# One block of instructions from the mixing layer's input projection to the end of the kernel

**Trace summary.** The page is one execution under the profiler, slowest core; times in us unless marked ns, Lnnn a source line. Parts: engine busy times, 40 slices in busy tenths (PEclk is TensorE's granted clock), DMA queues, the critical chain, the costliest instruction groups (busy, mean ns, idle before and its releaser), DMA issues. The chain is left out here.

```text
span 1149.0 us, 16894 instructions; the slowest of 8 cores (1138.2 to 1149.0 us)
## 1 busy us (share of the span) xinstructions
PE 1053.2 (92%) x4875; PEld 851.8 (74%) x4875; DVE 798.3 (69%) x1086; ACT 506.6 (44%) x872; POOL 353.0 (31%) x297
## 2 busy tenths in 40 slices
PE   2799999999999999989999999999878999869896
PEld 2578788888888888867787887889755557757685
DVE  3676768686878687476678887522573558679997
ACT  0344323232323233232564364623555545568694
POOL 0012666565656566200230000000131312434352
PEclk9989999999999999999999999999978999979898
DMA  8913455545454545387998520423541004389990
GB/s 238 276 43 111 130 184 156 175 147 184 147 183 147 184 154 176 101 260 226 255 284 249 175 65 1 151 74 106 155 110 39 1 1 147 148 238 314 322 315 19
DMA packets 126549, 183.55 MB, mean 160 GB/s; under 512 B 13738, under 2 KB 68074, under 8 KB 126459
## 3 DMA queue, kind: packets, MB, share of 16 engines
q1 hardware_dynamic: 115228, 147.35, 41.5%
q0 software_dynamic: 11232, 35.13, 10.4%
HBM read 168.78 MB, written 12.59 MB: 158 GB/s over the span
## 5 line engine op out<-in xcount | busy, mean ns | idle before, releaser
L1243 DVE SCALAR_TENSOR_TENSOR late_part_late<-ada_rows,far_silu_c,late_part_late 128x1024 f32<-128x1024 f32 x56 | 98.4, 1757 | 51.4 <-DMA ada_rows<-in_w_ada 51.4
L534 ACT ACTIVATE ffn1A_t_hi<-ffn1A_t 128x512 fp32r<-128x512 f32 x80 | 48.3, 626 | 112.1 <-POOL ffn1A_t L526 96.6
L658 PE MATMUL ffn_banks<-ffn1S_s_hi,ffn1A_t_hi 128*128 128x512 f32 x240 | 93.8, 391 | 0.0
L658 PE MATMUL ffn_banks<-ffn1S_s_hi,ffn1A_t_lo 128*128 128x512 f32 x240 | 93.4, 389 | 0.0
L658 PE MATMUL ffn_banks<-ffn1S_s_lo,ffn1A_t_hi 128*128 128x512 f32 x240 | 93.4, 389 | 0.0
L554 DVE TENSOR_TENSOR ffn1A_t_lo<-ffn1A_t,ffn1A_t_hi 128x512 fp32r<-128x512 f32 x80 | 72.6, 928 | 9.2 <-ACT ffn1A_t_hi L534 9.2
L914 PE MATMUL ffn_banks<-ffn1B_d_hi 128*128 128x512 f32 x188 | 74.3, 395 | 3.5 <-DVE ffn1B_d_lo L892 3.2
L526 POOL TENSOR_TENSOR ffn1A_t<-ffn_raw_u,ffn_raw_g 128x512 f32<-128x512 f32 x20 | 27.0, 1352 | 153.1 <-DMA ffn_raw_u<-in_ffn_wu 146.2
L914 PE MATMUL ffn_banks<-ffn1B_d_lo,ffn1B_d_hi 128*128 128x512 f32 x188 | 73.9, 393 | 0.0
L914 PE MATMUL ffn_banks<-ffn1B_d_hi,ffn1B_d_lo 128*128 128x512 f32 x188 | 73.7, 392 | 0.0
L534 ACT ACTIVATE ffn1A_b_hi<-ffn_raw_g 128x512 fp32r<-128x512 f32 x40 | 25.0, 626 | 107.2 <-DMA ffn_raw_g<-in_ffn_wg 87.5
(11 more groups left out here) (473 smaller groups left out, 3085.3 us busy)
## 6 DMA issues: line engine op xcount, KB each, us to landing
ada_rows<-in_w_ada POOLq DMA_DIRECT2D x56, 512.0 KB, 4.7
ffn_raw_g<-in_ffn_wg SPq DMA_DIRECT2D x22, 512.0 KB, 5.3
ffn_raw_u<-in_ffn_wu SPq DMA_DIRECT2D x22, 512.0 KB
early_w<-in_w_ada SPq DMA_DIRECT2D x16, 512.0 KB, 10.3
over_late_slot<-in_ffn_wg SPq DMA_DIRECT2D x3, 2048.0 KB, 17.0
hidden<-ffn1A_c SPq DMA_DIRECT2D x22, 256.0 KB, 6.0
hidden<-ffn1A_u SPq DMA_DIRECT2D x22, 256.0 KB, 6.1
ffn1R_pair<-hidden POOLq DMA_DIRECT2D x22, 256.0 KB, 7.9
```

Source lines behind the costliest of these rows:

```text
L534: act.activation(self.b_hi[w][:, :], self.block_of(w), ACT.Copy).then_inc(self.rounded, 1)
L658: last = pe.matmul(out, b[w][:, cols], u[a][:, c, :], start=(not joins and c == 0 and m == 0), stop=(c == KC - 1 and m == 2), skip_group_c ...
L1243: dve.scalar_tensor_tensor(out=part_late[:, v, :], in0=ada[:, n % 2, :], scalar=silu_c[:, k:k + 1], in1=part_late[:, v, :], op0=ALU.mult, ...
```

**Old kernel.**

- time, median of 2 runs: 1153.17 us (1151.33 to 1155.01)
- the profiled execution: 1150.57 us, span of its slowest core 1149.0 us
- spans of the eight cores: 1138.2 to 1149.0 us
- mean granted TensorE clock of the cores: 0.964 to 0.973
- busy share of the span on core 0: PE 92%, VectorE 69%, ScalarE 44%, GpSimd 31%
- HBM: 168.78 MB read, 158 GB/s over the span

**Task.**

```python
x = layer_norm(ALPHA * x + 0.5 * (1 + g1) * swiglu(x * (1 + sc1) + sh1, ffn1_wg, ffn1_wu, ffn1_wd), ln_g[0], ln_b[0])
h = (x * (1 + sc2) + sh2) @ w_in
q, kc, vc, ks, vs, kw, vw, gate_logits, cq, ckv, k_rope = split(h)     # rope on q, kc, ks, kw, k_rope
# compress: windows of 32 tokens, stride 16
k_cmp = gelu((kc[windows] + pos_k).flat @ k_w1) @ k_w2                 # v_cmp likewise from vc
o_nsa = gate0 * attend(q, k_cmp, v_cmp) + gate1 * attend(q, ks, vs) + gate2 * attend_window(q, kw, vw)
o_mla = attend(rms_norm(cq) @ w_uq, rms_norm(ckv) @ w_ukv, k_rope)     # all causal
x = layer_norm(ALPHA * x + (1 + g2) * (concat(o_nsa, o_mla) @ w_out), ln_g[1], ln_b[1])
x = layer_norm(ALPHA * x + 0.5 * (1 + g3) * swiglu(x * (1 + sc3) + sh3, ffn2_wg, ffn2_wu, ffn2_wd), ln_g[2], ln_b[2])
```

**Patch.**

- **One block.** The stages `project_in`, `prepare`, attention and `finish` become one block of instructions; both barriers go, and each reader waits on the semaphores of what it reads. The semaphores of the first feed-forward layer are cleared by GpSimd while the projection has begun.
- **Compression inside the projection.** The columns of vc are projected with swapped operands, so that they come out transposed; kc is transposed after the second block of columns. The positions' part of the first compression product is summed apart on VectorE (`sum_w1`) and added by one matmul with ones, so that the array of blocks with positions added is not built. All of w1 (4.2 MB) is loaded ahead of the third block of w_in; before, its pieces were loaded between the blocks. Transposes and the queries' up-projection stand between the chunks of the last block of columns (kw, vw).
- **Masks.** Where a block is masked whole, a row of the mask (0 or -1e30) lies in the low keys' tile and is multiplied by a row of ones in the query tile; the mask product with the identity is left only for 128 columns (256 in the window branch) instead of all 1024 (640). The masked input blocks are zeros in place of the later tokens' values, and the tokens lie in another order of tiles in memory.
- **Split keys.** The high keys of the sparse heads are copied to the other half of the partitions by 8 DMA transfers, not by a second ScalarE activation; the low keys are written once.
- **End.** Six of the 16 chunks of the output projection are multiplied inside the last two large units of attention; the third slot of weights is loaded during attention; the last two down-projections are merged in the order TAIL_CHUNKS.
- **Deal.** Cores 0 to 7 take the output blocks 7, 1, 5, 3, 6, 0, 4, 2: cores 0 to 3 have 20 unmasked blocks in all, cores 4 to 7 have 16.

```diff
+OWN_BLOCKS = (7, 1, 5, 3, 6, 0, 4, 2)
...
 BLOCKS = ((COL_KC, 4 * GROUPS * HD, range(TT), "all", HA_KC), (COL_CKV, KV_RANK + ROPE_M, range(TT), "all", HA_CKV),
-          (COL_Q, HEADS * HD, (OWN,), "own", HO_Q), (COL_KW, 2 * GROUPS * HD, range(WINDOW_FIRST, TT), "all", HA_KW),
-          (COL_GATE, N_GATE + Q_RANK, (OWN,), "own", HO_GATE))
-
-AFTER_K, AFTER_Q, AFTER_KW = 1, 3, 4
+          (COL_Q, HEADS * HD, (OWN,), "own", HO_Q), (COL_GATE, N_GATE + Q_RANK, (OWN,), "own", HO_GATE),
+          (COL_KW, 2 * GROUPS * HD, range(WINDOW_FIRST, TT), "all", HA_KW))
+
+def slot_of(tile):
...
+        @block.gpsimd
+        def _(pool):
+            nc.clear_and_free_semaphores(old_signals)
+            pool.memset(x2[:, 2 * TOKEN_COLS:2 * TOKEN_COLS + 1], 0.0).then_inc(cleared, 1)
...
+            for piece in range(W1_PIECES):
+                load_w1(sp, piece)
+            for n in range(2, blocks):
+                load(n, range(DC))
+            for kv_ in range(2):
+                for twice in range(2):
+                    sp.dma_start(w2_sb[kv_][:, :, twice * HD:(twice + 1) * HD],
+                                 w2[kv_][0].rearrange("(m p) d -> p m d", p=P)).then_inc(w2_in, 16)
...
+            for item in keys:
+                here, there = cols_of(item)
+                released(sp, item)
+                for g in range(GROUPS):
+                    own, other = slice(g * HD, (g + 1) * HD), slice((1 - g) * HD, (2 - g) * HD)
+                    sp.dma_start(k_hi[other, g, item[1], there].bitcast(F32), k_hi[own, g, item[1], there].bitcast(F32)).then_inc(keys_in[item[1]], 16)
...
+            def sum_w1(kv_):
+
+                dve.wait_ge(w1_in[kv_], 16 * W1_PIECES // 2)
+                for a in range(CMP_PAIRS):
+                    w, p = w1_sb[:, kv_, a, :], pos_sb[:, kv_, a:a + 1]
+                    if a:
+                        dve.wait_ge(w1_summed, kv_ * CMP_PAIRS + a)
+                        one = dve.scalar_tensor_tensor(out=w1_sum[kv_], in0=w, scalar=p, in1=w1_sum[kv_], op0=ALU.mult, op1=ALU.add)
+                    else:
+                        one = dve.tensor_scalar(w1_sum[kv_], w, p, None, ALU.mult)
+                    one.then_inc(w1_summed, 1)
...
+            def values_turned(c, half):
+
+                item = ("x", 1, half)
+                if c == 0:
+                    vacated(pe, item)
+                for m, (u, which) in enumerate(((u_hi, 0), (u_hi, 1), (u_lo, 0))):
+                    last = pe.matmul(bank(item), place(which, 0, c)[:, BY_ROWS:BY_ROWS + P], u[:, c, half * HALF:(half + 1) * HALF],
+                                     start=(c == 0 and m == 0), stop=(c == DC - 1 and m == 2))
+                if c == DC - 1:
+                    last.then_inc(turned, 1)
+                return last
...
+            def compress(kv_):
+
+                at = bank(("cmp", kv_, 0))[:, 0:CMP_HIDDEN]
+                vacated(pe, ("cmp", kv_, 0))
+                for half in range(2):
+                    released(pe, ("x", kv_, half))
+                for a in range(CMP_PAIRS):
+                    first = kv_ * TOKEN_COLS + a % (CMP_PAIRS // 2) * P + a // (CMP_PAIRS // 2)
+                    pe.matmul(at, x2[:, first:first + P], w1_sb[:, kv_, a, :], start=(a == 0), stop=False)
+                pe.wait_ge(w1_summed, (kv_ + 1) * CMP_PAIRS)
+                pe.matmul(at, ones[:, :], w1_sum[kv_], start=False, stop=True).then_inc(products_done, 1)
...
+            for n in (2, 3):
                 for c in range(DC):
                     pe.wait_ge(split, n * DC + c + 1)
-                    last = rows(n, c, BLOCKS[n][2])
-                    if c < DC - 1:
-                        last.then_inc(used, 1)
+                    chunk(n, c, BLOCKS[n][2], True)
+            for kv_ in range(2):
+                pe.wait_ge(w1_in[kv_], 16 * W1_PIECES // 2)
+                compress(kv_)
+            pe.wait_ge(kv_scaled, 1)
+            for m in range(4):
+                turn_item(("kv", m // 2, m % 2))
+            is_roped(pe, "kr")
+            for part in range(2):
+                turn_item(("kr", 0, part))
+            pe.wait_ge(cq_scaled, 1)
+            turn_item(("cq", 0, 0))
+            is_roped(pe, "own")
+            turn_item(("own", 0, 0))
+            for c in range(DC):
+                pe.wait_ge(split, 4 * DC + c + 1)
+                chunk(4, c, BLOCKS[4][2], True)
+                if c < 2:
+                    turn_item(("key", 0, c))
+                elif c == 2:
+                    turn_item(("hid", 0, 0))
+                elif c == 3:
+                    pe.wait_ge(latent.uq_in, 16 * Q_CHUNKS)
+                    released(pe, ("cq", 0, 0))
+                    for e in range(2):
+                        item = ("up", 0, e)
+                        vacated(pe, item)
+                        for k in range(Q_CHUNKS):
+                            last = pe.matmul(bank(item)[:, 0:HALF_Q], q_lat[k], uq[k][:, e * HALF_Q:(e + 1) * HALF_Q],
+                                             start=(k == 0), stop=(k == Q_CHUNKS - 1))
+                        last.then_inc(products_done, 1)
+                elif c == 4:
+                    turn_item(("hid", 1, 0))
+                elif c == 6:
+                    is_roped(pe, "q")
+                    for part in range(2):
+                        turn_item(("q", 0, part))
+            pe.wait_ge(w2_in, 64)
+            vacated(pe, ("out", 0, 0))
...
+FIRST_HEADS, LAST_HEADS = (0, 1, 4, 5, 6, 7), (2, 3)
+OUT_CHUNKS = [(e, c) for some in (FIRST_HEADS, LAST_HEADS) for e in range(2) for c in some]
+OUT_HALF_DONE = (len(OUT_CHUNKS) - len(LAST_HEADS), len(OUT_CHUNKS))
+HEADS_OF = {c: n for n, pair in enumerate(((0, 1), (4, 5), (6, 7), (2, 3))) for c in pair}
+
+
+ROUND_AFTER = {("turn", 5, 4): (0,), ("turn", 5, 5): (1,), ("turn", 5, 6): (2,), ("turn", 5, 7): (3,), ("turn", 6, 0): (4,),
+               ("turn", 6, 2): (5,), ("turn", 6, 4): (6,), ("turn", 7, 0): (7, 8, 9)}
+SPLIT_AFTER = {("turn", 5, 5): (0,), ("turn", 5, 6): (1,), ("turn", 5, 7): (2,), ("turn", 6, 1): (4,), ("turn", 6, 3): (5,),
+               ("turn", 7, 0): (6, 8, 9)}
+MULTIPLY_AFTER = {("apply", 5, 4): 0, ("apply", 5, 6): 1, ("apply", 5, 7): 2, ("apply", 6, 1): 3, ("apply", 6, 2): 4, ("apply", 6, 4): 5}
+ROUNDED_AHEAD = 10
+
+
...
-            return [(q[:, g, r, :], k[:, base + c0:base + c0 + w]) for k in (kh, kl)]
-
-        room = rooms[branch] if branch < 2 else rooms[2 + g]
-        return Unit(blocks, keys, key_of, len(blocks) * keys, mask, value, False, (0, 3)[g], branch == 0, branch == 2, gate, staged[n], 2, room)
...
+                        if masked_first:
+                            last = pe.matmul(to[:, 0:u.mask_to], self.ident_r[:, :], u.mask_of(c0, u.mask_to), start=False, stop=True)
...
+            if step in MULTIPLY_AFTER:
+                if MULTIPLY_AFTER[step] == 0:
+                    pe.wait_ge(self.exped, len(self.score_no))
+                self.weights.project_out(pe, MULTIPLY_AFTER[step])
...
+        def after_values(self, sp):
+            weights.load(sp, 0)
+            weights.load(sp, 1)
+
+        def after_rows(self, sp):
+            weights.load(sp, 2)
...
     def _(pe):
-
-        for e in range(2):
-            for c in range(DC):
-                ring.multiply(pe, ("o", e), c, out_hi[:, c, :], out_lo[:, c, :], acc[:, e, :], c == 0, c == DC - 1)
+        heads.pe(pe)
+        for q in range(len(MULTIPLY_AFTER), len(OUT_CHUNKS)):
+            ring.project_out(pe, q)
 
...
+TAIL_CHUNKS = [(0, 0, i) for i in range(4)] + [(0, 1, i) for i in range(3)] + [(1, 0, 0), (1, 0, 1), (0, 1, 3), (1, 1, 0), (1, 1, 1)]
+TAIL_HALF_DONE = (9, 12)
+TAIL_TURN, TAIL_ROUND, TAIL_HIDDEN = 4, 8, 6
...
+        for n, (later, e, i) in enumerate(TAIL_CHUNKS):
+            b = count - 2 + later
+            if n == TAIL_TURN:
+                turn_hidden(count - 1)
+            if n == 0 or (later, e, i) == (1, 0, 0):
+                pe.wait_ge(h_split, b + 1)
+            at = slice(i * P, (i + 1) * P)
+            ring.multiply(pe, ("t", 0), n, hidden_hi[:, b % 2, at], hidden_lo[:, b % 2, at], acc[:, e, :], False, n + 1 in TAIL_HALF_DONE)
 
...
+def seen_only(tokens, own):
+
+    cut = (own + 1) * P
+    return np.ascontiguousarray(np.concatenate([np.zeros_like(tokens[cut:]), tokens[:cut]], axis=0))
...
     x = np.asarray(inputs["x"])[0]
     cores = []
-    for core in range(CORES):
-        cores.append({"in_x": own_last(x, core)[None], **repeated, "in_rope_table": own_last(table, core), "in_masks": mask_table(core)})
+    for own in OWN_BLOCKS:
+        cores.append({"in_x": by_slots(seen_only(x, own))[None], **repeated, "in_rope_table": own_last(table, own), "in_masks": mask_table(own)})
```

More of the change, by code:

```diff
@@ L62 @@
 MASK_COLS = T + P + CMP_PAD
+MASK_PARTS = ((HALF, P), (T, P + CMP_PAD))
+MASKS = 2 * P + CMP_PAD
 MASKED = -1e30
@@ new lines, in project_in, with row_width, bank, ordinal @@
+        bank_of = dict(uses)
+        products = ("row", "cmp", "up", "out")
```

(89 more changed lines are left out.)

1172 lines of the change are left out of this document (615 added, 557 removed).

**Estimate beforehand.** Behind the first feed-forward layer TensorE was taken to set the time, except at idle, low-clock seams. Savings of 14 + 4.5 + 9 + 5 = 32 us, plus a little for clock, take 1153 to 1118 us, between 1099 and 1138.

**Outcome.** The kernel now needs 2.5% less time.

The changed kernel takes 1121.35 us, median of 11 runs (1118.48 to 1127.1), against 1151.44 us of the kernel before, timed beside it. The ratio is 0.9746, 95% interval 0.9719 to 0.9773: faster by 2.5%, some 30 us. In some executions of the kernel before and of three experiments the cores of one die, or of both, ran at a lower granted clock and the time was longer (up to 1273.67 us in the kernel before); medians of times take them in, ratios and stretches do not.

The account below looks back on a forecast made before the run.

Parts of the forecast that it names:

- the clock without a row: At the seams between stages: a little added to the 32 us sum for a higher clock, giving 1118 us.
- Preparation: Old preparation stage, 47.1 us with about 31 us of full-clock work: at most 16 us go by interleaving, 14 taken.
- the work in front: Projection ahead of the old preparation stage: gains nothing, as it has as many columns as before.
- a chain of norms and rope: In preparation: norms, gelu and rope stay a chain, so 14 us is taken of at most 16.
- Masks: Attention's mask products: some 10,200 columns or 20 matmuls of 512 go, at 0.227 us each, 4.5 us saved.
- Attention as a whole: Attention: narrower mask products save 4.5 us, while six output-projection chunks moved into it still cost 4 us there.
- six chunks at 4 us: Six output-projection chunks multiplied inside attention: they still cost 4 us there.
- Output projection: Output projection: 6.88 us of idle go and 48 matmuls drop from 13.84 to 10.9 us; 9 us saved.
- Second feed-forward layer: Second feed-forward layer: DMA queues full, 2 MB loaded earlier removes 6 us of transfer; with merged tail, 5 us saved.
- The merged tail: End of the second feed-forward layer: merged down-projections, counted with the early-loaded slot in one saving of 5 us.
- The way to the other side: Strict engine order: early w1 (27 us), VectorE's chained sums or key copies hold TensorE, ending at 1160 us; slower has 0.03.
- Zeros: Masked input blocks: zeros in place of tokens take no instruction away, so the first 800 us or so stay.

**Why the prediction was right, and which steps were not.**

**The main cause.** The kernel became 30 us faster because TensorE stands still less, and runs less at a lower granted clock, between its stages. From the first transpose of the projection to the first score of attention it took 135.4 us in place of 158.8: idle of 16.9 us became 1.2, the cost of the lower clock of 8.7 us became 2.4, and the work at full clock changed by 1.2 us only. With the same work in another order (the kw and vw rows multiplied ahead of the compression, not between the copies behind it, and kc's transposes behind all rows) the stretch took 149.8 us: order alone carries 14.4 of its 23.4 us. The rest, 9.0 us, stays with the barriers and the dropped work together. A further 10.1 us came at the output projection, of which 7.0 by rounding and splitting weights while attention still ran.

**The total.** Forecast 1118 us, 1099 to 1138; measured 1121.35. The direction and the mechanism, a TensorE that stands idle at a low clock between the stages, were right. That the amount met was luck: the terms gave 32 us (3 more were added for the clock without a row), and preparation brought 9.4 us more than its term, attention and output projection together 7.7 less, and the second feed-forward layer 5.1 less.

**Preparation: 14 us forecast, 23.4 measured.** The mechanism was right and the size off. The forecast looked only at the 47 us of the old preparation stage and carried 26 us of full-clock work in 40 over to them as 31. The whole stage has 34.55 us busy at a clock of 0.82, which is 28.3, so that 18.8 us could go and not 16. It took the work in front as fixed, but the projection before it also lost 4.0 us to idle and 3.2 us to the clock. About half of the latter, right at its start, the changed kernel still loses; of the rest it has almost nothing. The forecast also took off 2 us for a chain of norms and rope that the interleaving hid.

**Masks: 4.5 us forecast, 1.4 us shown.** The term multiplied columns by their full-clock time, as if TensorE set the pace of all of attention. With the wide mask products put back attention had 4.2 us more of work and grew by 1.4 us: idle and the cost of the clock fell by 1.4 us each, since some of the products stand where TensorE waits for exponentials anyway.

**Attention as a whole: about 0.5 us less forecast (masks less six chunks at 4 us), 4.3 us more measured.** This step failed. Its work at full clock grew by 0.4 us, its idle by 3.1 and the cost of the clock by 1.1. With the six chunks multiplied behind attention it took 2.3 us less. The longest stop is at the start: TensorE stops 5.08 us for the first exponentials, against 1.91 before. Of these 3.2 us, 0.9 come from ScalarE, which is still at keys, gates, values and two table loads; the rest is that TensorE gets through its ready scores in 2.26 us in place of 4.57 and waits longer for the same engines. What else makes up the 4.3 us was not separated.

**Output projection: 6.9 us of idle and 2.9 of clock, said as 9, and 4 more by work moved into attention; measured 10.1.** The idle did not all go: the stop of 6.88 us ahead of it became one of 1.85 on its first chunk behind attention. The gain came less from moving products than from moving what feeds them: with all 16 chunks multiplied behind attention the stretch took 19.5 us against 19.0, and only with the rounding and splitting moved back as well 26.5.

**Second feed-forward layer: 5 us forecast, nothing measured (113.7 to 113.8).** This step failed. It read full DMA queues, share 1.01, as the limit, though in the same 20 us TensorE was busy 19.86 us at a clock of 1.00, so that there was nothing to free. With the third slot's 2 MB loaded 11.3 us later against attention's end the layer took 113.7 us. TensorE's one long stop there is for VectorE. The changed kernel, VectorE's timeline, and then TensorE's wait for it:

```profile
1052.99 0.68 DVE L3149 TENSOR_TENSOR kept_kv<-banks_up,kept_kv 128x512 f32<-128x512 f32 x1
1053.59 1.78 DVE L3161 SCALAR_TENSOR_TENSOR last_x_own<-last_x_own,last_g 128x1024 f32<-128x1024 f32 x1
1055.83 2.31 DVE L3163 SCALAR_TENSOR_TENSOR last_x_own<-last_b,last_x_own 128x1024 f32<-128x1024 f32 x1 [0.46 <-DVE last_x_own L3161]
1058.07 2.48 DVE L2957 TENSOR_TENSOR over_keys_chunk_lo<-keys_place_k_m,over_keys_chunk_hi 128x512 fp32r<-128x512 f32 x4
```

```profile
1058.89 0.76 PE L2980 MATMUL banks_gate<-over_keys_chunk_hi,last_u_hi 128*128 128x512 f32 x1 [3.96 <-DVE over_keys_chunk_lo L2957]
```

Two operations on the residual stand between the splits of two weight blocks and hold TensorE for 3.96 us. ScalarE's copies that feed the next splits had ended at 1055.66 us. The kernel before has the same stop, of 3.61 us:

```profile
1085.58 0.76 PE L2691 MATMUL finish_gate_ps<-finish_chunk_hi,finish_u_hi 128*128 128x512 f32 x1 [3.61 <-DVE finish_chunk_lo L2681]
```

No wait of this layer, in either kernel, is put down to a DMA. The merged tail, the other part of the 5 us, was not tested alone.

**The way to the other side**, w1 ahead of the third block of weights or the chained sums on VectorE holding TensorE up, did not come: TensorE was busy 90.99 of 90.99 us in the first part of the merged stretch and 42.59 of 43.80 in the rest.

**Zeros.** The forecast that they change nothing by themselves held: with real tokens and the blocks dealt in order the stretches behind the first layer add up to 399.3 us against 396.9, at clocks of 0.971 to 0.979 against 0.972 to 0.978.

The Trainium skill ("TensorE: Matmul & The Clock Gate", part 1, What's actually happening) has TensorE's clock fall to half after idle and return once it is busy. The traces agree: with nothing of the output projection done ahead TensorE idled 3.62 us at the end of attention, its next matmul took 0.77 us where later ones take 0.40, and the granted clock over the seam was 0.79. The Trainium skill ("TensorE: Matmul & The Clock Gate", part 1, Seeing it yourself) also says that once three cores of a die run dense matmuls the die is held to 13/16 of the clock, and that all-zero operands do not bring this about. The profiled executions do not bear the first out for this kernel: with all eight cores busy on real tokens, 24 matmuls of 512 columns took 5.44 us in the kernel before, 0.227 us each, and the cores' mean granted clocks were 0.964 to 0.973. Taking the zeros away slowed nothing, but only the masked tokens had been zeros, so all-zero operands were not tested.

**What to carry to other kernels.**

At a seam between stages, price idle and clock together on both sides of it, the clock only where the engine is busy, and look for independent matmuls to put between the copies: here their order alone gave 14.4 us. Work that is moved or removed counts by its length only where TensorE sets the pace, so put it back once to see. Full DMA queues do not show a bound by transfers: look at what the stops name and at how busy TensorE is in the same row, and try one load later.

**What the runs showed of the hardware.**

- Added matmuls can be nearly free, because they take the place of idle and of low clock: 4.2 us of products in attention cost 1.4 us, and 3.9 us of products moved into the seam cost 0.5 us. A reordering without any added work cost 11.5 us.
- The granted clock followed the order of the work, and putting real tokens for zeros did not move it: 0.93 in the last 49 us of the stretch with the kw and vw rows first, 1.00 in the same part of the changed kernel, and 0.971 to 0.979 over the cores with tokens against 0.972 to 0.978 with zeros.
- A table load took 1.28 us each time, and two stood ahead of the first exponential, one for the gates' Exp and one for the scores', with only copies between them.
